# Every other weight load of the last stage begun by ScalarE on its own DMA queue

## The chip, the cores and the metric

The kernel runs on one core of one Trainium2 chip. The core has TensorE (PE in the profile), VectorE (DVE), ScalarE (ACT), GpSimd (POOL) and SyncE (SP), and 16 DMA engines that move data between HBM and the on-chip memory. Every engine runs its own instruction stream, in order, and the streams meet only at semaphores. The metric is device time in microseconds (us) of one execution; a DMA is begun by an instruction in the stream of some engine, and that engine's stream goes on when the instruction is done, not when the data has landed.

## The reference, cut to what matters

One transformer layer in float32 for 256 tokens of width 2048. What runs before the mixture of experts (a linear recurrence, a windowed attention, the routing) is not touched by the change. The part that counts here is this:

```python
    for e in range(N_EXPERTS):                      # 32 experts, top-2 per token
        hdn = jax.nn.silu(t @ w1[e]) * (t @ w3[e])  # w1, w3: 2048 x 512
        out = out + combine[:, e:e + 1] * (hdn @ w2[e]).astype(F32)   # w2: 512 x 2048
...
        h = h + hier_moe(rmsnorm(h, g_moe[i]), ...)
        pe = rmsnorm(p[i] @ w_ple[i], g_ple[i])
        gate = jax.nn.sigmoid((rmsnorm(h, g_pg[i]) @ w_pg[i]).astype(F32) + b_pg[i].astype(F32))  # w_pg: 2048 x 2048
        h = h + (gate * pe.astype(F32)).astype(h.dtype)
```

## The kernel before

**Experts.** The 32 experts are done in quads of four, with 32 gathered tokens each, so that four experts fill the 128 rows of TensorE. All their weights come from HBM once. The first 16 experts are finished one after the other; for the last 16 (the "open" experts, four quads q = 0 to 3) only the products with w1 and w3 and the first quarter of the columns of w2 are done expert by expert. Their weights come in a ring of 12 places of 1 MB each.

**The last stage.** The other columns of w2 are done in pieces i = 1 to 3 of 512 output columns each, so that the gate's product with w_pg can begin on the first 512 columns of h while the others are still being made. For a piece i, TensorE does for every quad q: `gate_unit` (eight units u in all, the product of 512 finished columns of h with four rows-blocks of w_pg, of piece i - 1), `w2_piece(i, q)` (four k, each against one load of w2), and `scatter_piece(i, q - 1)`, which adds the quad's rows to their tokens. After the last quad come `scatter_piece(i, 3)`, gate unit 7 and `turn_piece(i)`, the transposes of the new 512 columns. After piece 3 follow nine `out_unit` (L2392), which end in the stores.

**The 64 loads of the stage.** `piece_loads()` lists them in the order in which they are needed; I number them 0 to 63. 0 to 3 are the four blocks of w_pg for piece 0; then for i = 1, 2, 3 come 16 loads of w2 (q by q, k by k: 4 to 19, 24 to 39, 44 to 59) and four of w_pg (20 to 23, 40 to 43, 60 to 63). Each is 1 MB: one of w_pg has rows of 8 KB, one of w2 rows of 2 KB. `PLACED[load]` gives each load one of 15 places (the ring's 12 and three more in dead buffers) and the value of the semaphore `open_used` from which that place is free; TensorE counts `open_used` up by one after the last product with each loaded MB. Before, SP begins all 64, one after the other, each after a wait on `open_used` (L605 for w2, L613 for w_pg), after it has begun the loads of the open experts (L524, and L596 for the first columns of w2).

**ScalarE in the stage.** It copies each finished w2 product out of PSUM (`copy_y`, L992), which `scatter_piece` waits for, copies half of each transposed piece (L1013, which the next gate unit waits for), and sums squares (L1017). For the open experts it copies and applies the activation (L996, L1002). Its stream had no DMA in this stage.

The order of the waits on ScalarE before is this:

```python
            def copy_y(i, q):
                m = OPEN_QUADS * i + q
                act.wait_ge(open_used, w2_used(i, q, 3))
                if m >= 2:
                    act.wait_ge(piece_ps, m - 1)
                act.activation(Ys[:, m % 2, :], ps[:, 4 + m % 2, :], ACT.Copy).then_inc(y_copied, 1)
```

Of the kernel before, what the change touches and what calls it, by code (L numbers as in the profile page):

```python
# [51 lines left out]
QUAD = 4  # L52
# [6 lines left out]
OPEN_QUADS = 4  # L59
FULL_QUADS = QUADS - OPEN_QUADS  # L60
FULL = FULL_QUADS * QUAD
OPEN = NE - FULL
W13_CHUNKS = 8
PIECES = 4
QUAD_PAIRS = 2 * W13_CHUNKS + 2
QUAD_CHUNKS = 2 * QUAD_PAIRS
# [97 lines left out]
def w2_used(i, q, k):  # L164

    if i == 0:
        return QUAD_CHUNKS * q + 4 * W13_CHUNKS + k + 1
    return OPEN_CHUNKS + 20 * (i - 1) + 4 * q + k + 1


def w_pg_used(i, kk):

    return OPEN_CHUNKS + 20 * i + 16 + kk + 1
# [11 lines left out]
def piece_loads():  # L185

    order = []
    for i in range(1, PIECES):
        w2_ = [("w2", i, q, k) for q in range(OPEN_QUADS) for k in range(4)]
        w_pg_ = [("w_pg", i - 1, kk, 0) for kk in range(4)]  # L190
        order += w_pg_ + w2_
    return order + [("w_pg", PIECES - 1, kk, 0) for kk in range(4)]


def place_pieces():


    free = {}
    pairs = OPEN_QUADS * QUAD_PAIRS
    for g in range(pairs - PAIRS, pairs):  # L200
        slot = slot_of(2 * g)
        free[slot] = (open_pair_used(g), g // PAIRS + 1)
        free[slot + 1] = (open_pair_used(g), OPEN_QUADS if g % QUAD_PAIRS >= 16 else 0)
    gathered = QUAD_CHUNKS * (OPEN_QUADS - 2) + 4 * W13_CHUNKS
    free[RING] = (gathered, 0)
    for late in (RING + 1, RING + 2):
        free[late] = (gathered + 1, 0)
    placed = {}
    for load in piece_loads():
        what, i, q, k = load  # L210
        place = min(free, key=lambda s: (free[s][0], s))
        after, uses = free[place]
        placed[load] = (place, after, uses + 1)
        free[place] = (w2_used(i, q, k) if what == "w2" else w_pg_used(i, q), uses + 1)
    return placed


PLACED = place_pieces()


def build(nc, x, p, positions, g_mix, w_in, conv_w, conv_b, w_a, b_a, w_i, b_i, lam, g_q, g_k, sinks,
          g_out_lru, g_out_attn, w_out, g_moe, w_rg, b_rg, w_re, b_re, w1, w3, w2,
          w_ple, g_ple, g_pg, w_pg, b_pg, out):
    with ExitStack() as ctx:
# [3 lines left out]
        def sem(name):  # L228
            return ctx.enter_context(nc.semaphore(name))
# [29 lines left out]
        def part(lo, n, *dims):  # L259
            v = area[:, lo:lo + n]  # L260
            if len(dims) == 2:
                return v.rearrange("p (a b) -> p a b", a=dims[0])
            if len(dims) == 3:
                return v.rearrange("p (a b c) -> p a b c", a=dims[0], b=dims[1])
            if len(dims) == 4:
                return v.rearrange("p (a b c d) -> p a b c d", a=dims[0], b=dims[1], c=dims[2])
            return v
# [67 lines left out]
        places = [ring[:, slot, :] for slot in range(RING)] + [part(0, CH), hs_flat[:, 0:CH], hs_flat[:, CH:2 * CH]]  # L335
# [13 lines left out]
        open_loaded = [sem(f"open_loaded{s}") for s in range(PLACES)]  # L349
        chunks_used, open_used = sem("chunks_used"), sem("open_used")  # L350
# [49 lines left out]
        w_pg_v = w_pg[0].rearrange("(k p) n -> p k n", p=P)  # L400
# [3 lines left out]
        w2_v = w2[0].rearrange("e (p k) n -> e p k n", k=4)  # L404

        def gain(j, k):

            return prmT[:, (80, 96)[j] + k:(80, 96)[j] + k + 1]
# [46 lines left out]
        def w_block(j, half, n):  # L455
            return ring[:, (pair_chunk(j) + 2 * n + half) % RING, :]
# [14 lines left out]
        def w_last(engine, j):  # L471
# [3 lines left out]
            engine.wait_ge(products_ps, PRODUCTS * (j + 1 + LRU_GROUPS) + 4)  # L475
            return w_block(j, 1, 0)

        block = ctx.enter_context(nc.Block())


        @block.sync
        def _(sp_q):
# [20 lines left out]
            for c in range(16):  # L503
                part_, n, cq = c // 8, c // 2 % 4, c % 2
# [78 lines left out]
            for g in range(OPEN_QUADS * QUAD_PAIRS):  # L583
                q, r = divmod(g, QUAD_PAIRS)
# [8 lines left out]
                else:  # L593
                    e = FULL + QUAD * q
# [2 lines left out]
                                       w2_v[e:e + QUAD, :, 2 * (r - 16) + half, 0:512].rearrange("e p n -> p e n")  # L597
                                       ).then_inc(open_loaded[slot + half], 16)

            def w2_piece_load(i, q, k):  # L600

                place, after, _ = PLACED["w2", i, q, k]
                e = FULL + QUAD * q
                sp_q.wait_ge(open_used, after)
                sp_q.dma_start(places[place].rearrange("p (e n) -> p e n", e=QUAD),  # L605
                               w2_v[e:e + QUAD, :, k, 512 * i:512 * i + 512].rearrange("e p n -> p e n")
                               ).then_inc(open_loaded[place], 16)

            def w_pg_load(i, kk):

                place, after, _ = PLACED["w_pg", i, kk, 0]
                sp_q.wait_ge(open_used, after)
                sp_q.dma_start(places[place], w_pg_v[:, 4 * i + kk, :]).then_inc(open_loaded[place], 16)  # L613

            for what, i, q, k in piece_loads():
                if what == "w2":
                    w2_piece_load(i, q, k)
                else:
                    w_pg_load(i, q)

            for u, (t, at, width, _) in enumerate(OUT_UNITS):
                sp_q.wait_ge(out_ready, u + 1)
                sp_q.dma_start(out_v[:, t, at:at + width], z[:, t, at:at + width]).then_inc(out_stored, 16)
# [75 lines left out]
        def _(act):  # L699
# [283 lines left out]
            with act.Else():  # L983
                act.nop()

            def copy_y(i, q):

                m = OPEN_QUADS * i + q
                act.wait_ge(open_used, w2_used(i, q, 3))
                if m >= 2:  # L990
                    act.wait_ge(piece_ps, m - 1)
                act.activation(Ys[:, m % 2, :], ps[:, 4 + m % 2, :], ACT.Copy).then_inc(y_copied, 1)  # L992

            for j in range(OPEN):
                act.wait_ge(open_used, QUAD_CHUNKS * (j // QUAD) + W13_CHUNKS * (j % QUAD + 1))
                act.activation(H13, ps[:, 0, :].rearrange("p (m k) -> p k m", k=4), ACT.Copy).then_inc(open_h13, 1)  # L996
                if j % QUAD == 0:
                    act.wait_ge(open_g_ps, j // QUAD + 1)
                    act.activation(Gs[:, j // QUAD, :, :], ps[:, 3, 0:T].rearrange("p (t q) -> p t q", t=NT), ACT.Copy
                                   ).then_inc(open_g, 1)  # L1000
                act.wait_ge(open_h13T, j + 1)
                act.activation(SL, ps[:, 2, 0:8 * SLOTS].rearrange("p (k s) -> p k s", k=4)[:, :, 0:SLOTS], ACT.Silu  # L1002
                               ).then_inc(open_silu, 1)
                if j % QUAD == QUAD - 1:
                    copy_y(0, j // QUAD)

            for i in range(PIECES):
                if i:
                    for q in range(OPEN_QUADS):
                        copy_y(i, q)  # L1010
                act.wait_ge(turn_ps, 2 * i + 1)
                for kk in range(2):
                    act.activation(hT_pieces[:, i % 2, kk, :], ps[:, 2, T * kk:T * kk + T], ACT.Copy,  # L1013
                                   scale=gain(1, 4 * i + kk)).then_inc(turn_act, 1)
                for t in range(NT):
                    act.wait_ge(ss_ready, 1 + NT * i + t)
                    act.activation(junk_piece, h[:, t, 512 * i:512 * i + 512], ACT.Square,  # L1017
                                   accum_out=pieces[:, 0, t, i:i + 1]).then_inc(ss_ready, 1)
            for u, (t, at, width, _) in enumerate(OUT_UNITS):
                piece = z[:, t, at:at + width]  # L1020
                act.wait_ge(z_ready, u + 1)
                act.activation(piece, piece, ACT.Sigmoid).then_inc(gate_ready, 1)
# [720 lines left out]
        def _(pe_):  # L1743
# [569 lines left out]
            def in_place(what, i, q, k):  # L2313
                place, _, uses = PLACED[what, i, q, k]
                pe_.wait_ge(open_loaded[place], 16 * uses)
                return places[place]
# [149 lines left out]
```

## Time and profile before

| | us |
|---|---|
| median of three timed runs (1341.5 to 1343.38) | 1343.05 |
| the profiled execution, its own time | 1340.9 |
| its span, first to last instruction | 1338.8 |
| TensorE busy in the span | 1056.8 (79%) |
| ScalarE busy in the span | 173.3 (13%) |
| share of the chain that ended last: DMA / TensorE | 48% / 47% |

Times inside the profile are counted from the span's start. An instruction that begins a DMA is shown on its engine with a q (SPq, ACTq): its duration is the time for which the engine's stream stood at it, and "to landing" is the time from its start until its semaphore told that all the data had arrived. A piece of the chain "DMA ring<-in_w" is such a flight on which the next step waited.

### The profile page before, as it was taken

The page shows a single profiled execution, that of the slowest core. Times are in us where ns is not written, and L with a number is a line of the kernel's source. Part 1 is how long each engine was busy: PE and PEld are TensorE (multiplying, and loading weights), DVE is VectorE, ACT ScalarE, POOL GpSimd, SP SyncE. Part 2 cuts the span into 40 slices and gives each one's busy share as a digit, 9 for nine tenths or more (in the row PEclk, how much of TensorE's full clock was granted, in tenths as well). Part 3 has the DMA queues.
Part 4 walks back from the last instruction along what each step waited for, and adds up shares of the span by engine and source line. Part 5 has one row for each costly group of instructions (what it writes and reads, how often), then busy time and mean ns, then how long its engine had stood idle before and what let it go on. Part 6 is the DMA issues. An engine that isn't in the chain of part 4 may idle for free.

```text
span 1338.8 us, 13874 instructions
## 1 busy us (share of the span) xinstructions
PE 1056.8 (79%) x5946; PEld 488.9 (37%) x5946; DVE 390.4 (29%) x528; ACT 173.3 (13%) x336; POOL 33.9 (3%) x42
## 2 busy tenths in 40 slices
PE   8999999999957787665766765667566557899998
PEld 4458886446422233222222222223232212233333
DVE  1778857955412212211121220000000000111116
ACT  1211417113100110000000000000000000110112
POOL 0111000000000020000000000000000000000000
PEclk9999999999988988888888887877887877899999
DMA  9453436387999999999999999999999999999991
GB/s 351 140 198 118 150 134 251 135 297 287 409 418 430 434 426 426 429 428 429 428 432 429 426 424 429 415 426 426 416 428 415 427 427 409 388 397 389 394 346 63
DMA packets 89468, 476.13 MB, mean 356 GB/s; under 512 B 10096, under 2 KB 10496, under 8 KB 67904
## 3 DMA queue, kind: packets, MB, share of 16 engines
q1 hardware_dynamic: 83312, 471.88, 86.5%
q0 software_dynamic: 560, 2.88, 0.6%
q10 hardware_dynamic: 5536, 0.47, 0.4%
q8 instruction: 49, 0.80, 0.2%
q14 instruction: 11, 0.09, 0.0%
HBM read 473.12 MB, written 2.10 MB: 355 GB/s over the span
## 4 chain that ended last, share of the span: by engine, by line
DMA 48%; PE 47%; DVE 2%; SPq 1%; issue 1%; ACT 0%; POOL 0%; DVEq 0%
DMA ring<-in_w 48%; PE ps L1817 7%; PE ps L2199 6%; PE ps L2005 6%; PE ps L2374 4%; PE ps L2279 4%; PE ps L1790 4%; PE ps L2334 3%; PE ps L1771 2%; PE ps L2392 2%; PE ps L2165 2%; PE ps L2347 1%; PE ps L2158 1%; SPq L605 1%; SPq L524 1%
## 5 line engine op out<-in xcount | busy, mean ns | idle before, releaser
L2279 PE MATMUL ps<-ring,area 128*32 128x512 f32 x1024 | 165.4, 800 | 124.6 <-DMA ring<-in_w 124.6
L2199 PE MATMUL ps<-ring,area 128*32 128x512 f32 x976 | 146.6, 720 | 112.0 <-DMA ring<-in_w 112.0
L1547 DVE TENSOR_TENSOR h<-ps,h 128x2048 f32<-128x2048 f32 x32 | 73.3, 2292 | 287.9 <-PE ps L2165 287.9
L2279 PEld LDWEIGHTS ps<-ring,area 128*32 128x32 f32 x1024 | 43.3, 139 | 232.2 <-issue 232.2
L2199 PEld LDWEIGHTS ps<-ring,area 128*32 128x32 f32 x976 | 31.4, 121 | 207.8 <-issue 207.5
L1602 DVE TENSOR_TENSOR hT<-area,ps 128x128 f32<-128x128 f32 x16 | 4.6, 289 | 316.6 <-ACT area L1002 316.6
L2158 PE MATMUL ps<-area,hs 128*128 128x128 f32 x512 | 64.3, 279 | 0.6 <-DVE area L1528 0.6
L2158 PEld LDWEIGHTS ps<-area,hs 128*128 128x128 f32 x512 | 59.6, 192 | 10.7 <-issue 10.7
L2334 PE MATMUL ps<-ring,hT 128*32 128x512 f32 x472 | 57.5, 619 | 7.2 <-DMA ring<-in_w 4.4
L2243 PE MATMUL ps<-ring,area 128*32 128x512 f32 x496 | 56.5, 595 | 8.2 <-DMA ring<-in_w 8.2
L1817 PE MATMUL ps<-ring 128*128 128x256 f32 x256 | 56.9, 381 | 0.0
L2374 PE MATMUL ps<-ring,area 128*128 128x512 f32 x112 | 52.0, 597 | 2.0 <-ACT area L1013 2.0
L1817 PEld LDWEIGHTS ps<-ring 128*128 128x128 f32 x256 | 48.2, 190 | 6.5 <-issue 0.3
L2005 PE MATMUL ps<-ring,hs 128*128 128x512 f32 x112 | 49.5, 593 | 0.0
L950 ACT ACTIVATE area<-ps 128x512 f32<-128x512 f32 x16 | 9.6, 597 | 295.9 <-PE ps L2199 295.9
L996 ACT ACTIVATE area<-ps 128x512 f32<-128x512 f32 x16 | 9.6, 597 | 293.6 <-PE ps L2279 293.6
L2165 PE MATMUL ps<-area 32*128 32x512 f32 x256 | 44.0, 764 | 0.0
L1817 PE MATMUL ps<-ring,hT 128*128 128x256 f32 x192 | 42.7, 381 | 0.0
L1817 PEld LDWEIGHTS ps<-ring,hT 128*128 128x128 f32 x192 | 36.2, 190 | 5.5 <-issue 0.8
L1700 DVE TENSOR_TENSOR area<-ps,area 128x512 f32<-128x512 f32 x16 | 11.1, 692 | 75.6 <-PE ps L2374 75.6
L2347 PE MATMUL ps<-hT 128*128 128x512 f32 x64 | 32.1, 632 | 0.7 <-ACT hT L992 0.7
L1771 PE MATMUL ps<-ring,hT 128*128 128x512 f32 x64 | 31.0, 642 | 1.1 <-DVE hT L1048 1.1
(334 smaller groups left out, 1086.4 us busy)
## 6 DMA issues: line engine op xcount, KB each, us to landing
ring<-in_w SPq DMA_DIRECT2D x126, 2048.0 KB, 20.9
ring<-in_w SPq DMA_DIRECT2D x63, 1024.0 KB, 14.7
ring<-in_w SPq DMA_DIRECT2D x14, 4096.0 KB, 25.2
ring<-in_w_in SPq DMA_DIRECT2D x28, 1024.0 KB, 11.0
ring<-in_w_out SPq DMA_DIRECT2D x16, 1024.0 KB, 9.6
ring<-in_w_pg SPq DMA_DIRECT2D x11, 1024.0 KB, 14.5
area<-in_w SPq DMA_DIRECT2D x2, 2048.0 KB, 14.9
hs<-in_w SPq DMA_DIRECT2D x4, 1024.0 KB, 14.6
```

Of the source, the lines that this page charges most:

```text
L1547: dve.tensor_tensor(h[:, t, :], ps[:, bank:bank + 4, :].rearrange("p b n -> p (b n)"), h[:, t, :], ALU.add).then_inc(acc_done, 1)
L1771: ins = mm(ps[:, 2 + 2 * g + t, :], hT[:, k, P * t:P * t + P], w[:, k % 4, :], start=(k == 0), stop=(k == KD - 1))
L1790: ins = mm(ps[:, IN_BANKS[i], :], y[:, kk, :], w[:, 512 * kk:512 * kk + 512], start=(kk == 0), stop=(kk == 7))
L1817: ins = mm(out_, y[:, kk, :], w[:, kk, :], start=(opens and kk == 0), stop=(kk == 7), skip_group_check=not opens)
L2005: ins = mm(ps[:, bank, :], y[:, kk, :], w[:, 512 * kk:512 * kk + 512], start=(first and kk == 0), stop=(kk == 3), skip_group_check=not first)
L2158: ins = mm(ps[:, bank, P * (k % 4):P * (k % 4) + P], hs[:, t, k, :], SEL[:, t, :], start=(t == 0), stop=(t == NT - 1))
L2165: ins = mm(ps[:, bank + g, :], G[SLOTS * g:SLOTS * g + SLOTS, t, :], YG[SLOTS * g:SLOTS * g + SLOTS, :], start=True, stop=True)
L2199: ins = mm(ps[SLOTS * g:SLOTS * g + SLOTS, 0, :], XG[:, b, k, SLOTS * e:SLOTS * e + SLOTS], s[:, D_EXP * kk:D_EXP * kk + D_EXP], start=(k ...
L2243: ins = mm(ps[SLOTS * g:SLOTS * g + SLOTS, 3, :], HDN[:, k, :], s[:, 512 * g:512 * g + 512], start=(k == 0), stop=(k == 3))
L2279: ins = mm(ps[SLOTS * g:SLOTS * g + SLOTS, 0, :], XG[:, b, k, SLOTS * e:SLOTS * e + SLOTS], s[:, D_EXP * kk:D_EXP * kk + D_EXP], start=(k ...
L2334: ins = mm(ps[SLOTS * e:SLOTS * e + SLOTS, 4 + m % 2, :], HDNs[:, QUAD * q + e, k, :], rows[:, 512 * e:512 * e + 512], start=(k == 0), sto ...
L2374: ins = mm(ps[:, u % 2, :], hT_pieces[:, i % 2, kk, P * t:P * t + P], rows[:, 512 * n:512 * n + 512], start=(kk == 0), stop=(kk == 3))
```

## The change

The 64 loads are dealt out in turn. SP begins the even numbers, each after its own wait as before. ScalarE begins the odd numbers on its own DMA queue. `loads_between(first, last)` stands at several places in ScalarE's stream and begins those odd loads whose places come free at a count of `open_used` above `first` and up to `last`, each after a wait for that count. The places are: ahead of the copy in `copy_y` (all whose places come free before that copy's own wait ends; for i = 0 a wider stretch), ahead of the copies of the transposed piece (those freed by gate unit 7), and between the open experts (where no load falls). What each load moves, its place, its count and its semaphore stay as they were.

```diff
+        def piece_load(queue, load):
+
+            what, i, q, k = load
+            place = PLACED[load][0]
+            if what == "w2":
+                e = FULL + QUAD * q
+                queue.dma_start(places[place].rearrange("p (e n) -> p e n", e=QUAD),
+                                w2_v[e:e + QUAD, :, k, 512 * i:512 * i + 512].rearrange("e p n -> p e n")
+                                ).then_inc(open_loaded[place], 16)
+            else:
+                queue.dma_start(places[place], w_pg_v[:, 4 * i + q, :]).then_inc(open_loaded[place], 16)
...
-            for what, i, q, k in piece_loads():
-                if what == "w2":
-                    w2_piece_load(i, q, k)
-                else:
-                    w_pg_load(i, q)
+            for load in piece_loads()[0::2]:
+                sp_q.wait_ge(open_used, PLACED[load][1])
+                piece_load(sp_q, load)
...
+            def loads_between(first, last):
+
+                for load in piece_loads()[1::2]:
+                    if first < PLACED[load][1] <= last:
+                        act.wait_ge(open_used, PLACED[load][1])
+                        piece_load(act, load)
+
             def copy_y(i, q):
 
                 m = OPEN_QUADS * i + q
+                loads_between(w2_used(i, q, 0) - (W13_CHUNKS + 1 if i == 0 else 1), w2_used(i, q, 3))
                 act.wait_ge(open_used, w2_used(i, q, 3))
...
             for j in range(OPEN):
+                if j % QUAD:
+                    used = QUAD_CHUNKS * (j // QUAD) + W13_CHUNKS * (j % QUAD)
+                    loads_between(used - W13_CHUNKS, used)
...
                     for q in range(OPEN_QUADS):
                         copy_y(i, q)
+                if i:
+                    loads_between(w2_used(i, OPEN_QUADS - 1, 3), w_pg_used(i - 1, 3))
                 act.wait_ge(turn_ps, 2 * i + 1)
```

The instructions of TensorE, VectorE and GpSimd keep their order. ScalarE's stream from the last open expert into piece 1 stood like this before (the two L992 are `copy_y` of quads 2 and 3 of the first columns; "hT" is the buffer that holds them here):

```order
L992 ACTIVATE hT<-ps 128x512 [waits piece_ps,open_used]
L996 ACTIVATE area<-ps 128x512 [waits open_used]
...
L996 ACTIVATE area<-ps 128x512 [waits open_used]
L1002 ACTIVATE area<-ps 128x128 [waits open_h13T]
L992 ACTIVATE hT<-ps 128x512 [waits piece_ps,open_used]
L1013 ACTIVATE area<-ps,prmT 128x256 [waits turn_ps]
L1013 ACTIVATE area<-ps,prmT 128x256
L1017 ACTIVATE area,pieces<-h 128x512 [waits ss_ready] x2
L992 ACTIVATE hT<-ps 128x512 [waits piece_ps,open_used] x4
```

In the changed kernel the same place reads as follows (L995 is `copy_y`, L1002 and L1008 the open expert's copy and activation, L1021 the copy of the transposed piece; L488 begins a load of w_pg, L484 one of w2):

```order
L488 DMA hs<-in_w_pg 128x2048 [waits open_used]
L995 ACTIVATE hT<-ps 128x512 [waits piece_ps,open_used]
L1002 ACTIVATE area<-ps 128x512 [waits open_used]
...
L1002 ACTIVATE area<-ps 128x512 [waits open_used]
L1008 ACTIVATE area<-ps 128x128 [waits open_h13T]
L488 DMA ring<-in_w_pg 128x2048 [waits open_used]
L484 DMA ring<-in_w 128x4x512 [waits open_used] x5
L995 ACTIVATE hT<-ps 128x512 [waits piece_ps,open_used]
L1021 ACTIVATE area<-ps,prmT 128x256 [waits turn_ps]
L1021 ACTIVATE area<-ps,prmT 128x256
L1025 ACTIVATE area,pieces<-h 128x512 [waits ss_ready] x2
```

Load 1 now stands ahead of the copy of quad 2, an open quad earlier than the rest, and six loads (3, 5, 7, 9, 11, 13) stand ahead of the copy of quad 3.

Further on, at the end of piece 1, the changed stream of ScalarE is this (loads 27 and 29 ahead of the last copy, 31 and 33, into the buffers area and hs, ahead of the copies of the transposed piece):

```order
L484 DMA ring<-in_w 128x4x512 [waits open_used] x2
L995 ACTIVATE hT<-ps 128x512 [waits piece_ps,open_used]
L484 DMA area<-in_w 128x4x512 [waits open_used]
L484 DMA hs<-in_w 128x4x512 [waits open_used]
L1021 ACTIVATE area<-ps,prmT 128x256 [waits turn_ps]
L1021 ACTIVATE area<-ps,prmT 128x256
```

Before, no DMA stood between these; at the end of piece 2 it is the same with loads 47, 49 and 51, 53.

## Rows read from the trace of the kernel before

**Rows 1.** Stretches: busy us (count) of PE, PEld, DVE, ACT, POOL; clock; DMA; GB/s.

```profile
820.00:1130.00 310.00, 197.58 (x1291) 76.77 (x1290) 12.84 (x35) 15.03 (x35) 0.62 (x1) 0.80 1.01 421
1130.00:1157.50 27.50, 20.60 (x93) 6.34 (x93) 3.84 (x7) 2.87 (x8) 0.00 (x0) 0.88 1.03 400
1157.50:1305.00 147.50, 143.32 (x600) 54.97 (x600) 21.72 (x34) 12.87 (x28) 0.00 (x0) 0.99 1.02 383
```

**Rows 2.** The chain that ended last, 1140 to 1263: start, us, what.

```profile
1140.97 14.53 DMA ring<-in_w
...
1157.47 8.91 PE ps L2374 x16
1166.39 3.57 PE ps L2334 x32
...
1210.86 7.07 PE ps L2374 x16
...
1247.87 14.53 DMA ring<-in_w
```

**Rows 3.** Waits of PE, 1158 to 1306: who for whom, us, times, longest.

```profile
PE ps L2334 <- DMA ring<-in_w: 1.2, 2, 0.9
```

**Rows 4.** SP's single DMA issues: start, us, then line, tile, count.

```profile
211.52 0.51 SPq L485 DMA_DIRECT2D ring<-in_w_out  x1
212.08 4.27 SPq L485 DMA_DIRECT2D ring<-in_w_out  x1
...
1162.77 2.58 SPq L605 DMA_DIRECT2D ring<-in_w  x1
```

**Rows 5.** Start of issue to landing: L605 from 1150 to 1175; L485 from 209 to 222.

```profile
DMA to landing us min/median/max: 14.2/14.5/16.1
...
DMA to landing us min/median/max: 5.2/12.7/17.1
```

**Rows 6.** ScalarE's timeline at 269 to 282: its second small load there, and what follows.

```profile
269.72 11.40 ACTq L883 DMA_DIRECT2D area<-in_w_re  x1
281.22 0.63 ACT L892 ACTIVATE area<-h 128x512 f32<-128x512 f32 x1 [25.89 <-issue]
```

**Rows 7.** DMA packets and queues, 1132.1 to 1134: packets, MB, share; GpSimd's load.

```profile
DMA packets 97, 0.79 MB, mean 414 GB/s; under 512 B 1, under 2 KB 1, under 8 KB 1
...
q1 hardware_dynamic: 49, 0.39, 49.5%
q0 software_dynamic: 48, 0.39, 49.4%
...
area<-in_b_pg POOLq DMA_DIRECT2D x1, 1024.0 KB, 9.5
```

**Rows 8.** ScalarE's timeline: start, us, line, tile, count, idle before and releaser.

```profile
1129.83 0.28 ACT L1002 ACTIVATE area<-ps 128x128 f32<-128x128 f32 x1 [1.20 <-PE ps L2310]
1135.85 0.60 ACT L992 ACTIVATE hT<-ps 128x512 f32<-128x512 f32 x1 [5.74 <-PE ps L2334]
...
1198.77 0.84 ACT L1013 ACTIVATE area<-ps,prmT 128x256 f32<-128x256 f32 x2 [6.88 <-PE ps L2360]
...
1250.30 0.84 ACT L1013 ACTIVATE area<-ps,prmT 128x256 f32<-128x256 f32 x2 [6.88 <-PE ps L2360]
```

**Rows 9.** TensorE's timeline: the first product of gate unit 0.

```profile
1142.04 1.10 PE L2374 MATMUL ps<-area 128*128 128x512 f32 x2 [1.02 <-ACT area L1013]
```

**Rows 10.** Landings of loads begun at 1117.29, 1123.27, 1124.33, and 1181.83 and 1235.45 (both 21.5).

```profile
ring<-in_w SPq DMA_DIRECT2D x1, 1024.0 KB, 14.9
...
hs<-in_w_pg SPq DMA_DIRECT2D x1, 1024.0 KB, 16.4
...
ring<-in_w_pg SPq DMA_DIRECT2D x1, 1024.0 KB, 20.4
...
ring<-in_w SPq DMA_DIRECT2D x1, 1024.0 KB, 21.5
```

**Rows 11.** A stretch in which loads of w2 alone are moved; columns as rows 1.

```profile
1200.00:1230.00 30.00, 29.82 (x116) 11.53 (x116) 3.54 (x6) 2.13 (x6) 0.00 (x0) 1.00 1.05 387
```

More of the change, by code:

```diff
@@ L598, in _ @@
                                        ).then_inc(open_loaded[slot + half], 16)
[L600 to L613, printed above, removed]
-            for what, i, q, k in piece_loads():
-                if what == "w2":
-                    w2_piece_load(i, q, k)
-                else:
-                    w_pg_load(i, q)
+            for load in piece_loads()[0::2]:
+                sp_q.wait_ge(open_used, PLACED[load][1])
+                piece_load(sp_q, load)
             for u, (t, at, width, _) in enumerate(OUT_UNITS):
```

## The prediction, made before the changed kernel ran

> **What bounds the kernel now.** I read the stretches first [rows 1]. Up to 1130 the open experts run at the pace of their weights: DMA is full at 421 GB/s and TensorE works 198 of 310 us. From 1157.5 to 1305 TensorE is busy 143 of 147.5 us at a granted clock of 0.99 while DMA is full as well, at 383 GB/s. So the stage begins bound by DMA and goes on bound by both. The chain of what ended last shows the handover [rows 2]: at 1155.5 TensorE starts on a load that has just landed (14.53 us after its issue at 1140.97), and from 1157.47 the chain is TensorE's own products, broken once by a landing at 1262.4. The list of TensorE's waits says the same in a sum: 1.2 us for DMA in all of 1158 to 1306 [rows 3].
>
> Then SP's single issues [rows 4]. A load of w2 holds SP for 2.58 us, though nothing is left to wait for: its place has been free for some time. That is the queue pushing back. A load lands 14.5 us after its issue began [rows 5], and w2 moves at 387 GB/s [rows 11], so 1.05 million bytes take 2.71 us; the issue ends 14.5 - 2.58 = 11.9 us before the landing, which is 4.4 transfers. From an empty queue it looks the same: at 209 five loads with the same 2 KB rows go in at about half a us each (the fifth is the one at 211.52), and the sixth holds SP for 4.27 us. A queue thus takes about 4.4 loads of w2 and makes its engine stand for more. On SP nobody minds. ScalarE stood once like this: its load at 269.72 held it 11.40 us, and its next activation came right behind [rows 6].
>
> **The change, part by part.** Bytes, places and free counts are the same, so DMA's total work is unchanged. What moves is who stands at a full queue, and in which order loads arrive.
>
> *The issues themselves.* 32 issues at about 0.5 us [rows 4] are some 16 us of ScalarE's stream, which is busy 12.9 of 147.5 us [rows 1]. Those ahead of a copy wait for counts that come up to two products before the copy's own, so they lie under TensorE's products; I take 0. Without that cover it would be 0.5 us at each of three piece ends, 1.5 in all.
>
> *Load 1 goes early.* It is begun ahead of quad 2's copy, some 80 us before, while DMA is the bound. Loads of w_pg landed at 1139.7 and, two later, at 1144.7 [rows 10], so one takes 2.5 us; quad 3 comes that much later, and SP's list is that much shorter afterwards. ScalarE's last activation of the open experts moves from 1129.8 [rows 8] to 1132.3, and the last load of the first w2 columns from 1117.29 + 14.9 = 1132.2 [rows 10] to 1134.7. By itself this costs nothing at 1157, where the same bytes must have arrived.
>
> *Six issues ahead of quad 3's copy.* This is the term that decides. At 1132.4 ScalarE begins 3, 5, 7, 9, 11 and, when quad 3's last product is counted, 13. The first is one of w_pg, then come five of w2: by the 4.4 of above, 13 cannot go in until about 0.6 of load 5 has left. How long that takes follows from how two queues share. GpSimd's 1 MB load shows it: between 1132.1 and 1134 its queue and SP's moved 48 and 49 packets, 414 GB/s together [rows 7]. They take turns packet by packet. So ScalarE's loads jump ahead of SP's backlog, and 8 KB packets of w_pg get four times the bytes of 2 KB ones. Data on an empty queue starts within 5.2 - 2.7 = 2.5 us of the issue [rows 5]; I take 1.5, with the rest for the completion. From 1134 on DMA has to move: the rest of the first w2 columns 0.7, GpSimd's load 2.5, loads 3, 0 and 2 at 2.5 each, 0.65 of load 5 (1.8) and the packets of load 4 that alternate with it (0.8). Sum 13.3, so 13 is in at 1147.3. Quad 3's copy, at 1135.85 before [rows 8], comes 11.5 later.
>
> From that copy to gate unit 0 it was 1142.04 - 1135.85 = 6.2 us [rows 8, 9] (scatter, addition to h, transposes, their copies); so the gate starts at 1153.5. Two gate units take 7.07, one w2 piece 3.57 [rows 2]; by then loads 4 to 7 are there. The first w2 piece of the stage ends at 1164.1 instead of 1157.47: **+6.7**. Of the 11.5, 4.8 are swallowed by waits for DMA that stood there before. The gate products after 1157.47 took 8.91 instead of 7.07 [rows 2], with a granted clock of 0.88 in the stretch before [rows 1]; that price of 1.8 moves to the restart after the longer stop, and I set one against the other.
>
> *What comes back.* With TensorE 6.7 us later the 1.2 us of later waits for DMA [rows 3] fall away: **-1.2**.
>
> *Two issues ahead of the turned piece's copies.* At the end of pieces 1 and 2, loads 31, 33 and 51, 53 stand ahead of copies on which TensorE waits directly. Held behind them in the queue are 25, 27, 29 (45, 47, 49). Load 25 lands at 1181.83 + 21.5 = 1203.3, load 45 at 1257.0 [rows 10]; 0.7 of them are through at 1202.5 and 1256.2, against copies at 1198.77 and 1250.30 [rows 8]. If TensorE came as early as before it would lose 3.7 and 5.9 us there. Being 6.7 late already, it loses nothing more. So these are a floor and no further term: if the first hold is shorter, they take over.
>
> *Order of arrival.* 9 and 11 overtake 6 and 8 by at most a load or two; at 1164 everything needed has landed, and later the two queues go level. 0, at most 2.7.
>
> Sum +6.7 - 1.2 = **+5.5 us**. The profiled execution took 1340.9, 2.15 under the median of 1343.05; 5.5 on each gives 1346.4 and 1348.5. I predict the median, 1348.5.
>
> **A rule that says otherwise.** The row: two queues together moved 414 GB/s [rows 7], no more than the 419 that 2.5 us for one load of w_pg means [rows 10]. The Trainium skill, "DMA: Bandwidth & Descriptors", section "Issuing engines are not separate DMA queues", says that DMAs from several engines run on the same 16 DMA engines, and that starting them from more engines saves only the time to start them. The trace agrees on the rate; by that rule alone the sum would be 0, the case "no hold" below.
>
> **The rivals.**
>
> *No hold.* ScalarE's queue takes all six. For it: ScalarE's second small load got in [rows 6] after 11.4 us although its first landed only later, so its queue may be deeper than SP's. Against: SP's five and then 4.27 [rows 4]. Then the copy is at 1139, 3 later, inside the 4.8 of swallowed waits; 0.6 to 2 for loads overtaken, less 1.2: about 1343.5, the same.
>
> *One stock for both queues.* Then ScalarE stands behind SP's full backlog at every issue. Each of the six waits for one transfer of SP's and one of its own, 5 x 5.4 + 5 = 32 us: copy at 1164, gate at 1170, w2 piece done at 1181, so +23.5 - 1.2 - 1.8 = +20.5, 1363.5. For it: the hold of 11.40 at 269.72 [rows 6]. Against: SP itself was not standing then. The same skill page, section "Queues, rings and completion order", says that SP and ACT own a ring each but no descriptor generator of their own; no row here shows a hold across queues.
>
> *Faster.* A w2 MB takes 2.71 us and one of w_pg 2.5, so 2 KB packets cost 0.21 us per load. If packets of two queues overlap where one queue's don't, and there is no hold, the eight w2 loads up to 1157 come 1.7 us sooner and the 1.2 us of waits go: 1340.2. Against it: 414 GB/s is no gain, but that was with 8 KB packets. It decides if w2 alone on two queues passes about 415 GB/s.
>
> **How the numbers follow.** Hold at ScalarE's own queue 0.58, no hold 0.20, one stock 0.12, faster 0.10. A measurement of this kernel tells about 0.2%, 2.7 us, from no change. The hold's own range is 1345 to 1353: the floor at piece 2, 5.9 less 1.2 and a short first hold, against load 5 wholly landed and the clock's 1.8 on top. An eighth of it falls under 2.7 us. Slower: 0.51 + 0.12 = 0.63; same 0.07 + 0.19 = 0.26; faster 0.11. The range of 1341 to 1358 leaves out the stock of both and most of the faster case, 0.2 together.
>
> **What would show it.** In the changed profile: load 13's issue on ACTq lasting 7 us or more with the copy at L995 behind it at about 1147; gate unit 0 at 1153 rather than 1142; no wait of TensorE for DMA from 1160 on; DMA at 383 to 400 GB/s on two queues. The prediction is wrong if ScalarE's issues all take 0.5 us, if w2 moves at over 410 GB/s, or if ScalarE's issues stand while its own queue is short.

## The result, and the profile after

The changed kernel takes 1352.56 us (median of 6 runs, 1350.31 to 1353.65), against 1342.96 for the kernel before in the same rounds (6 runs, 1341.5 to 1343.87). The ratio is 1.0075, with a 95% interval of 1.0063 to 1.0087: 9.6 us slower. Its profiled execution took 1352.48, with a span of 1350.7, which is 11.9 over the span of before (1338.8). That profile of before lies 2.1 under its median, so an account from profile to profile has 11.9 to explain, and the medians have 9.6.

The stretches first; the columns are as in [rows 1].

```profile
1130.00:1157.50 27.50, 10.01 (x46) 3.46 (x47) 1.58 (x3) 0.87 (x2) 0.18 (x1) 0.64 1.04 398
1157.50:1305.00 147.50, 144.46 (x608) 55.96 (x610) 20.95 (x33) 13.07 (x29) 0.00 (x0) 0.98 1.02 382
1200.00:1230.00 30.00, 28.98 (x121) 11.61 (x120) 5.62 (x9) 3.36 (x8) 0.00 (x0) 1.00 1.05 388
```

In the 27.5 us of the handover TensorE is busy for 10.0 instead of 20.6, and its granted clock is 0.64 instead of 0.88. The rate of DMA is that of before within 2 GB/s in each of them: 388 GB/s for w2 on two queues (third row) against 387 on one [rows 11].

ScalarE's timeline, one instruction at a time, at that place (L488 begins load 3, the five L484 load 5, 7, 9, 11 and 13, L995 is the copy of quad 3), and at the end of piece 1 (loads 31 and 33, then the copies of the turned piece):

```profile
1131.09 0.35 ACTq L488 DMA_DIRECT2D ring<-in_w_pg  x1
1131.47 0.45 ACTq L484 DMA_DIRECT2D ring<-in_w  x1
1131.96 0.52 ACTq L484 DMA_DIRECT2D ring<-in_w  x1
1132.52 4.94 ACTq L484 DMA_DIRECT2D ring<-in_w  x1
1137.50 8.21 ACTq L484 DMA_DIRECT2D ring<-in_w  x1
1145.75 5.30 ACTq L484 DMA_DIRECT2D ring<-in_w  x1
1151.15 0.60 ACT L995 ACTIVATE hT<-ps 128x512 f32<-128x512 f32 x1 [19.79 <-issue]
...
1209.46 0.37 ACTq L484 DMA_DIRECT2D area<-in_w  x1
1211.17 0.37 ACTq L484 DMA_DIRECT2D hs<-in_w  x1
1212.47 0.84 ACT L1021 ACTIVATE area<-ps,prmT 128x256 f32<-128x256 f32 x2 [6.88 <-PE ps L2368]
```

Three issues go in at about half a microsecond each, then three stand for 4.94, 8.21 and 5.30. Nothing in the program holds them but the queue: the counts of `open_used` that loads 9, 11 and 13 wait for are those after the last w1 and w3 product and after quad 3's second and fourth w2 products, and TensorE was through with these at 1129.2, by 1134.5 and at 1139.5. The copy starts right behind, at 1151.15 instead of 1135.85 [rows 8]. At the end of piece 1 the same kind of issue takes 0.37.

The issues of loads 3, 5 and 7, with the us to landing in the last column, show what the queue was full of:

```profile
ring<-in_w_pg ACTq DMA_DIRECT2D x1, 1024.0 KB, 11.2
...
ring<-in_w ACTq DMA_DIRECT2D x1, 1024.0 KB, 17.6
...
ring<-in_w ACTq DMA_DIRECT2D x1, 1024.0 KB, 22.5
```

So load 3 landed at 1142.3, load 5 at 1149.05 and load 7 at 1154.46. Load 11 went in at 1145.7, after load 3 had landed, and load 13 at 1151.05, 2.0 after load 5: ScalarE's queue has four loads in it each time that it lets the engine go on (at 1137.5 these are 3, 5, 7 and 9, none of them landed).

TensorE's waits from 1130 to 1320 (us in all, times, longest), and the chain that ended last (start, us, what; L2342 is a w2 piece, L2355 the scatter, L2368 the transposes, L2382 a gate unit, L2400 an output unit):

```profile
PE ps L2355 <- ACT hT L995: 12.3, 1, 12.3
PE ps L2342 <- DMA ring<-in_w: 3.1, 1, 3.1
```

```profile
1119.62 17.82 DMA ring<-in_w
1137.57 1.97 PE ps L2342 x8
1139.54 6.17 ACTq L484
1145.75 5.30 ACTq L484
1151.15 0.60 ACT hT L995
1151.80 3.79 PE ps L2355 x4
...
1160.01 9.45 PE ps L2382 x16
1169.46 3.57 PE ps L2342 x32
1173.03 7.07 PE ps L2382 x16
...
1212.47 0.85 ACT area L1021 x2
...
1264.01 0.85 ACT area L1021 x2
```

Followed along the chain, TensorE's lateness reads like this. The copy is 15.3 late: quad 3 ended 3.7 later (1139.54 against 1135.8), and the hold goes on for 11.6 after that. (It began before: load 11 stood from 1137.50, and the chain's 6.17 is what was left of its 8.21. So by these rows the copy would have come no sooner with quad 3 on time.) From the copy to the first gate product it takes 8.86, not 6.19 [rows 8, 9], so gate unit 0 is 18.0 late. The two gate units and the first w2 piece then take 13.0 us (9.45 and 3.57), where they took 15.4 with their waits for DMA (1142.04 to 1157.47): at the piece's end TensorE is 15.6 late (1173.03 against 1157.47). The next two gate units take 7.07 instead of 8.91 [rows 2], which leaves 13.7, and 13.7 it is at both turned copies (1212.47 and 1264.01 against 1198.77 and 1250.30 [rows 8]). At the end it is 11.9; of the 1.8 that come back, 1.2 are the waits for DMA of [rows 3], which are gone.

### The profile page after: what moved, and what is told of

The parts are those of the page before. It is cut to its first block, busy times and chain, and to the rows that moved or that the text cites. A ratio compares the mean times of both kernels' runs of the same rounds, so it can differ in the third digit from the quotient of the medians.

```text
span 1350.7 us, 13874 instructions
## 1 busy us (share of the span) xinstructions
PE 1061.0 (79%) x5946; PEld 491.3 (36%) x5946; DVE 390.3 (29%) x528; ACT 173.2 (13%) x336; POOL 33.9 (3%) x42
## 4 chain that ended last, share of the span: by engine, by line
PE 50%; DMA 44%; SPq 2%; DVE 2%; issue 1%; ACTq 1%; ACT 1%; POOL 0%; DVEq 0%
DMA ring<-in_w 43%; PE ps L1825 7%; PE ps L2382 6%; PE ps L2207 6%; PE ps L2013 6%; PE ps L2287 4%; PE ps L2342 4%; PE ps L1798 4%; PE ps L1779 2%; PE ps L2355 2%; PE ps L2400 2%; PE ps L2173 2%; PE ps L2166 1%; SPq L608 1%; ACTq L484 1%
## 5 line engine op out<-in xcount | busy, mean ns | idle before, releaser
L2287 PEld LDWEIGHTS ps<-ring,area 128*32 128x32 f32 x1024 | 43.6, 140 | 233.0 <-issue 232.9
L2207 PEld LDWEIGHTS ps<-ring,area 128*32 128x32 f32 x976 | 31.3, 121 | 202.5 <-issue 202.1
L2342 PE MATMUL ps<-ring,hT 128*32 128x512 f32 x472 | 55.0, 603 | 5.8 <-DMA ring<-in_w 3.1
L2382 PE MATMUL ps<-ring,area 128*128 128x512 f32 x112 | 51.9, 596 | 2.0 <-ACT area L1021 2.0
L1002 ACT ACTIVATE area<-ps 128x512 f32<-128x512 f32 x16 | 9.6, 597 | 294.8 <-PE ps L2287 294.8
L2355 PE MATMUL ps<-hT 128*128 128x512 f32 x64 | 33.7, 659 | 12.3 <-ACT hT L995 12.3
L2251 PEld LDWEIGHTS ps<-ring,area 128*32 128x32 f32 x496 | 16.7, 114 | 42.9 <-issue 41.8
```

The source lines that it names most:

```text
L2207: ins = mm(ps[SLOTS * g:SLOTS * g + SLOTS, 0, :], XG[:, b, k, SLOTS * e:SLOTS * e + SLOTS], s[:, D_EXP * kk:D_EXP * kk + D_EXP], start=(k ...
L2251: ins = mm(ps[SLOTS * g:SLOTS * g + SLOTS, 3, :], HDN[:, k, :], s[:, 512 * g:512 * g + 512], start=(k == 0), stop=(k == 3))
L2287: ins = mm(ps[SLOTS * g:SLOTS * g + SLOTS, 0, :], XG[:, b, k, SLOTS * e:SLOTS * e + SLOTS], s[:, D_EXP * kk:D_EXP * kk + D_EXP], start=(k ...
L2342: ins = mm(ps[SLOTS * e:SLOTS * e + SLOTS, 4 + m % 2, :], HDNs[:, QUAD * q + e, k, :], rows[:, 512 * e:512 * e + 512], start=(k == 0), sto ...
L2355: ins = mm(ps[:, 6 + t, :], Gs[:, q, t, :], Ys[:, m % 2, :], start=(q == 0), stop=(q == OPEN_QUADS - 1))
L2382: ins = mm(ps[:, u % 2, :], hT_pieces[:, i % 2, kk, P * t:P * t + P], rows[:, 512 * n:512 * n + 512], start=(kk == 0), stop=(kk == 3))
```

## The experiments

All times are medians. Theory H: ScalarE stands at its own full queue, and the copies behind it come late. Theory O: loads on the emptier queue overtake those that are needed first, wherever the copies stand. The two other rivals on record are tested along the way. Experiments 1 to 4 are set against 1342.56 for the kernel before (13 runs), 5 to 7 against 1342.24 (19 runs). Lines in an experiment can differ by a few from those of the changed kernel; the names in the rows tell which they are.

**1. Only three issues ahead of the copy.** Loads 9, 11 and 13 move behind the copies of the first turned piece.

```diff
-                loads_between(w2_used(i, q, 0) - (W13_CHUNKS + 1 if i == 0 else 1), w2_used(i, q, 3))
+                loads_between(w2_used(i, q, 0) - (W13_CHUNKS + 1 if i == 0 else 1),
+                              w2_used(i, q, 3) - (5 if m == OPEN_QUADS - 1 else 0))
...
                                    scale=gain(1, 4 * i + kk)).then_inc(turn_act, 1)
+                if i == 0:
+                    loads_between(w2_used(0, OPEN_QUADS - 1, 3) - 5, w2_used(0, OPEN_QUADS - 1, 3))
```

> ScalarE begins only loads 3, 5 and 7 ahead of quad 3's copy and 9, 11 and 13 right behind the copies of the first turned piece; all else as in the change. Theory of the held copy: in the changed kernel 3, 5 and 7 went in at 0.35 to 0.52 us each and the holds of 4.9, 8.2 and 5.3 us stood on 9, 11 and 13, so the copy comes at 1140 to 1142 instead of 1151.15 and the time falls to 1343 to 1347. Rival, order of arrival (the early load, and odd loads that overtake SP's): the first five loads share DMA as before, so the time stays at 1350 or above.

Measured: 1347.48 (1346.24 to 1349.84), ratio 1.0044 [1.0031, 1.0057], 4.9 over before and 5.1 under the change. TensorE's waits and ScalarE's timeline at the end of piece 1 (L1022 is the turned copy, L2385 a gate unit, L2345 a w2 piece):

```profile
PE ps L2385 <- ACT area L1022: 6.5, 3, 4.5
...
PE ps L2345 <- DMA ring<-in_w: 4.2, 3, 2.1
```

```profile
1198.49 1.69 ACTq L484 DMA_DIRECT2D area<-in_w  x1
1200.21 5.21 ACTq L484 DMA_DIRECT2D hs<-in_w  x1
1205.48 0.84 ACT L1022 ACTIVATE area<-ps,prmT 128x256 f32<-128x256 f32 x2 [10.85 <-issue]
```

The 12.3 us wait for quad 3's copy is gone, and half of the loss with it. What remains comes for the most part from the hold, which has moved to the turned copies, now that TensorE comes early enough to meet it (1.69 and 5.21 where the change itself has 0.37 and 0.37): TensorE is 2.8 late when it ends the last gate unit ahead of the first of them (1201.04 against 1198.29) and 8.6 late two gate units behind it (1215.87 against 1207.29). The 4.2 us for loads are no more than the kernel before has over the same stretch, 1130 to 1320:

```profile
PE ps L2334 <- DMA ring<-in_w: 4.4, 4, 1.6
```

**2. The late copy alone.** The kernel before, with SP beginning all 64 loads; ScalarE makes 15 copies that nobody needs ahead of quad 3's.

```diff
+                if m == OPEN_QUADS - 1:
+                    for _ in range(15):
+                        step(act.activation(junk_piece, hT_flat[:, 0:512], ACT.Copy))
                 if m >= 2:
                     act.wait_ge(piece_ps, m - 1)
```

> The kernel before, SP begins all loads; ScalarE does 15 idle copies of 128x512 one after the other ahead of quad 3's copy (some 11 us, the length of the hold). No load moves. Theory of the held copy: a late copy alone costs what the change costs: copy at about 1147, waits for DMA swallow about 4.8, the slow clock after the stop takes 2 to 5 back, 1349 to 1353. Rival, order of arrival: the late copy hides in the waits for DMA and costs little, 1343 to 1346.

Measured: 1346.54 (1342.65 to 1348.37, 8 runs), ratio 1.0029 [1.0018, 1.0040]: +4.0. Its profiled execution is the slowest of the eight, 7.5 over the profiled one of before. The copy starts at 1147.72, and TensorE waits for it as in the change (L2350 is the scatter):

```profile
PE ps L2350 <- ACT hT L995: 10.6, 1, 10.6
```

A late copy costs by itself, with no DMA on ScalarE, but less than H expected. Of its 11.9 us of lateness the idle copies make 9.9; quad 3 ended 1.9 later in this execution. From profile to profile it agrees with the change: 11.9 late gives +7.5, 15.3 late gives +11.9, some 4 swallowed both times (4.4 and 3.4). By the medians it does not quite (+4.0 and +9.6). Some of the change's loss may not be the copy's; these runs do not settle it, with an interval of +2.4 to +5.4 here.

**3. VectorE makes the copies.** The change, but quad 3's copy and those of the first turned piece are VectorE's, while ScalarE stands.

```diff
+                if m == OPEN_QUADS - 1:
+                    return
...
+            dve.wait_ge(open_used, w2_used(0, OPEN_QUADS - 1, 3))
+            dve.wait_ge(piece_ps, OPEN_QUADS - 2)
+            dve.tensor_copy(Ys[:, 1, :], ps[:, 5, :]).then_inc(y_copied, 1)
```

> All issues as in the change, but VectorE makes quad 3's copy and both copies of the first turned piece in ScalarE's place, so that nobody waits for ScalarE while it stands. Theory of the held copy: ScalarE stands as long as before (12 us and more), the copy comes at about 1140, the time is 1343 to 1347. Rival, order of arrival: loads arrive as in the change, so 1350 or above.

Measured: 1347.85 (1346.35 to 1350.19), ratio 1.0046 [1.0033, 1.0059]: +5.3, 4.7 under the change. ScalarE still stands at five loads of w2, and the chain that ended last no longer goes through it there but at the end of piece 1 (1.47 us ahead of the last copy, then these ahead of L1023, the turned copy):

```profile
1133.07 19.03 ACTq L484 DMA_DIRECT2D ring<-in_w  x5
```

```profile
1200.32 4.66 ACTq L484
...
1205.02 0.85 ACT area L1023 x2
```

The 19.03 us for which ScalarE stands are off the chain; what costs is the work that stands behind a held issue. Taken away in another way than in experiment 1, the first hold is worth the same (4.7 and 5.1), and the same floor takes over.

**4. No load of ScalarE's until the queues are level.** SP begins loads 0 to 14 and the even ones after, ScalarE the odd ones from 15.

```diff
-            for load in piece_loads()[0::2]:
+            for load in piece_loads()[0:15] + piece_loads()[16::2]:
...
-                for load in piece_loads()[1::2]:
+                for load in piece_loads()[15::2]:
```

> SP begins loads 0 to 14 and every even one from 16, ScalarE the odd ones from 15; no issue of ScalarE stands ahead of quad 3's copy and no load goes early. Theory of the held copy: nothing is held before 1158, so 1343 if the issues ahead of the turned pieces' copies go in freely, and 1346 to 1349 if the floor of 3.7 and 5.9 us that the prediction put there is real. Rival, order of arrival: 15, 17 and 19 overtake SP's backlog of 8 to 14 and TensorE waits for those: 1345 to 1350 with waits for DMA between 1160 and 1200.

Measured: 1347.8 (1346.46 to 1348.96), ratio 1.0042 [1.0029, 1.0055]: +5.2, with no copy of ScalarE's held. TensorE's waits, then the timelines of ScalarE and of SP, then the us to landing of SP's load 11 and ScalarE's load 15:

```profile
PE ps L2342 <- DMA ring<-in_w: 9.4, 3, 3.6
```

```profile
1156.69 2.09 ACTq L484 DMA_DIRECT2D ring<-in_w  x2
...
1167.32 0.37 ACTq L484 DMA_DIRECT2D ring<-in_w  x1
...
1157.05 4.56 SPq L484 DMA_DIRECT2D ring<-in_w  x1
...
1166.87 5.21 SPq L484 DMA_DIRECT2D ring<-in_w  x1
```

```profile
ring<-in_w SPq DMA_DIRECT2D x1, 1024.0 KB, 23.4
...
ring<-in_w ACTq DMA_DIRECT2D x1, 1024.0 KB, 9.9
```

The chain that ended last goes through SP's load 11:

```profile
1152.42 23.37 DMA ring<-in_w
...
1175.83 1.93 PE ps L2342 x8
```

This is O by itself. Load 15 is begun at 1156.69 and has landed at 1166.6; load 11, needed first and begun 4.3 us earlier, lands at 1175.8 and holds TensorE up (load 11 had landed at 1166.3 before). Of the three waits the longest, 3.6, is for quad 3's last load at 1137; the other two, 2.3 and 3.55, are the ones that cost. At 1166.2 TensorE is where it was before (1166.19 against 1166.32), and at the first turned copy it is 9.3 late (1208.09 against 1198.77), more than the waits because the products around them ran slow (the scatter took 3.43 us for 1.91). SP alone has the first 15 loads here, which the change deals to both queues, so this is not the price of the order in the change itself. The run also settles one rival: ScalarE's issue at 1167.32 takes 0.37 while SP stands 5.21 at its own, so there is no stock that the two queues share.

**5. No turned copy behind a full queue.** Experiment 1, and the two loads at the end of pieces 1 and 2 move behind the turned copies as well.

```diff
-                if i:
-                    loads_between(w2_used(i, OPEN_QUADS - 1, 3), w_pg_used(i - 1, 3))
                 act.wait_ge(turn_ps, 2 * i + 1)
...
+                else:
+                    loads_between(w2_used(i, OPEN_QUADS - 1, 3), w_pg_used(i - 1, 3))
```

> As e1_three_first, and loads 31, 33, 51 and 53 stand right behind the copies of the turned pieces instead of ahead of them, so no hold of ScalarE stands ahead of a copy that TensorE waits for; odd loads still arrive on ScalarE's queue. Theory now: three prices of which the largest shows: the held copy of quad 3, the held copies of the turned pieces (4.4 us at piece 1 in e1), and loads that overtake. Without both holds only the overtaking is left, at most one load: 1343 to 1345.5. Rival: the overtaking is the price in e1 and e3 and the hold at the turned piece only stood in its shadow: 1346.5 to 1348.5 as in e1.

Measured: 1345.47 (1342.78 to 1347.08, 9 runs), ratio 1.0026 [1.0016, 1.0036]: +3.2. TensorE's waits (L1020 is the turned copy):

```profile
PE ps L2345 <- DMA ring<-in_w: 5.0, 3, 3.0
...
PE ps L2385 <- ACT area L1020: 2.0, 2, 1.0
```

The waits for the turned copies are back at 1.0 each, which is what they are in the change. The 5.0 us for loads are hardly more than the 4.4 of the kernel before over the same stretch (experiment 1), so they do not account for the loss. This execution took 1342.91, 2.6 under the median of the nine, and in its chain the last copies of pieces 1 and 2 still come 1.24 and 1.54 us behind a held issue. So the 3.2 us of the median are measured, but what makes them up is not shown.

**6. How much lateness is free.** Experiment 2 with `range(7)`: 7 copies instead of 15.

> The kernel before with 7 idle copies of 128x512 on ScalarE ahead of quad 3's copy, 4.6 us, instead of 15. If the waits for DMA up to 1157 swallow about 4.8 us, as the prediction has it, this costs nothing: 1342 to 1343.5. If a late copy is paid from the first microsecond (4.0 us for the 10.6 of e2): 1344 to 1346.

Measured: 1341.7 (1340.15 to 1343.55, 11 runs), ratio 1.0001 [0.9992, 1.0010]. The copy starts at 1138.52, 2.7 later than before (7 copies are 4.6 us, but quad 3 ended sooner in this execution), and TensorE waits 5.3 us for it at no cost:

```profile
PE ps L2350 <- ACT hT L995: 5.3, 1, 5.3
```

Its restart (the first two gate units, L2377) is as slow as that of the change, which comes after a stop of 12.3: 8.87 us from the copy to the gate, then

```profile
1147.39 9.31 PE ps L2377 x16
```

What pays for it are waits for DMA that fall away: TensorE waits for no load behind the copy. Past this the lateness is paid for nearly in full: the eight copies more of experiment 2 (5.3 us) cost 4.5 us, +4.0 there against -0.5 here.

**7. Load 1 back on SP.** The change, but load 1, which stood ahead of quad 2's copy, is begun by SP.

```diff
-            for load in piece_loads()[0::2]:
+            for load in piece_loads()[0:2] + piece_loads()[2::2]:
...
-                for load in piece_loads()[1::2]:
+                for load in piece_loads()[3::2]:
```

> The change, but SP begins load 1 in its old turn, so no load goes early; ScalarE's six issues ahead of quad 3's copy stay. If the early load costs nothing, as the prediction has it, 1351.5 to 1353.5. If the 2.5 us by which it delays quad 3 are paid in full, because the late copy has already used up what could swallow them, 1349 to 1351.

Measured: 1352.26 (1351.42 to 1352.84), ratio 1.0079 [1.0065, 1.0093], 0.3 from the change. The early load costs nothing, quad 3 ends as late without it (1139.6), and the hold stands:

```profile
PE ps L2355 <- ACT hT L995: 12.7, 1, 12.7
```

## Why the prediction came out as it did

The direction, the mechanism and the place were right; 9.6 us came in place of 5.5, inside the range. The upper end of the range of the hold, 1353, was worked out from the two things that then came: load 5 wholly landed, and a price of the clock on top. From profile to profile the terms are these: the copy 15.3 late instead of 11.5, 4.8 swallowed as forecast, a restart that costs 5.0 and gives back 1.8 instead of nothing net, and 1.8 that come back instead of 1.2. That is 11.9 where the sum had 5.5. Step by step:

- **The issues themselves, 0, and load 1, 0.** Both hold: 0.35 to 0.52 us for an issue into a queue with room, and experiment 7 for load 1.
- **Six issues ahead of quad 3's copy.** The right term, mis-sized. Load 13 was to be in at 1147.3 and was in at 1151.05. The schedule of the transfers was good: from 1143 to 1152 ScalarE's queue and SP's moved 857 and 851 packets, in turns as forecast, and loads 5 and 7 landed 5.4 us apart, two loads' time at 2.71, so that 0.65 of load 5 had left by about 1147 (an estimate from these landings). What failed is the count of 4.4 loads: load 13 went in 2.0 us after load 5 had landed whole, and already the third load of w2, load 9, stood for 4.94 us, where a count of 4.4 would have let it in at once.
- **Where quad 3 ends.** Predicted 2.5 later, measured 3.7. Its last load was to land at 1134.7 and landed at 1137.4, after 17.8 us instead of 14.9 [rows 10]. Load 1, to which the prediction put the lateness, is not the reason, since it is as large without it (experiment 7). Nor are ScalarE's loads shown to be: the same flight took 18.3 us in experiment 4, where ScalarE had begun none yet, and 15.0 in experiments 3 and 5, where it had. It differs between executions with SP alone as well (15.0 in experiment 2, 16.6 in experiment 6), and in the change it lies under the hold.
- **4.8 of waits for DMA swallowed.** Right. The two gate units and the w2 piece took 15.4 before, and without a wait, at a granted clock of 1.00, they take 10.6 (7.07 and 3.57). Experiment 6 supports it: 2.7 late costs nothing. With the restart and what comes back later, 3.4 us are swallowed in all in the change, 4.4 in experiment 2.
- **The clock, set one against the other.** This failed. Stretches of the change, columns as in [rows 1]: the stop, the scatter and transposes after it, the first two gate units, the next two:

```profile
1140.00:1151.80 11.80, 0.00 (x1) 0.00 (x1) 0.00 (x0) 0.60 (x1) 0.00 (x0) 0.50 1.04 389
1151.80:1160.00 8.20, 5.75 (x12) 2.75 (x13) 2.16 (x4) 1.79 (x5) 0.00 (x0) 0.50 1.06 388
1160.00:1169.40 9.40, 9.39 (x18) 3.89 (x18) 0.69 (x1) 0.38 (x2) 0.00 (x0) 0.75 0.99 363
...
1173.10:1180.00 6.90, 6.90 (x16) 2.82 (x16) 0.69 (x1) 0.59 (x1) 0.00 (x0) 1.00 1.03 375
```

  The granted clock falls to its lower level in the stop, stays at 0.50 through the scatter and the transposes, and is back at 1.00 only by the second pair of gate units. The restart costs 2.7 us from copy to gate (8.86 against 6.19) and 2.4 in the first two gate units (9.45 against 7.07 for the next two): 5.0 in all, against the 1.8 that it gives back. Net some 3 us that the sum lacks. It is not a matter of the longer stop: after 5.3 us (experiment 6) the restart costs 4.9.
- **What comes back, -1.2.** 1.8 between the second turned copy and the end.
- **The floor at the turned copies.** Right that it adds nothing to the change (0.37 for each issue there) and takes over when the first hold is gone (experiments 1 and 3). In experiment 1 the copies come at 1205.48 and 1259.41, where the prediction had 1202.5 and 1256.2: 3 us more at both, as at the first hold.
- **Order of arrival, 0, at most 2.7.** Undersized as a price by itself, at least in another dealing of the loads: 5.2 us in experiment 4. (The 3.2 us of experiment 5 are not traced to it.) In the change it can't be seen as a wait, because TensorE is 13.7 us late and everything has landed.

The three prices (the late copy, 4.0 in experiment 2; the held turned copies, 4.9 and 5.3 in experiments 1 and 3, where they are the longest waits; the overtaken loads, 5.2 in experiment 4) do not add up to a sum: with the first hold in place the two others show no wait at all.

The rivals: *no hold* falls with the three long issues, *one stock* with experiment 4, *faster* with 388 against 387 GB/s. On this last point the rule of the Trainium skill that the prediction set beside the trace ("DMA: Bandwidth & Descriptors", section "Issuing engines are not separate DMA queues") is borne out; by that rule alone the change would have cost nothing, and the 9.6 us are what it leaves out, the stream of the issuing engine above all.

Open: why ScalarE's queue held already its third load of w2 (behind one of w_pg) when SP's had taken five from empty [rows 4]; and how the 9.6 us of the median split between the late copy and the overtaken loads, since experiment 2 gives one answer by profiles and another by medians; and what makes up the 3.2 us of experiment 5. That GpSimd begins the odd loads was not tried. No version here beats the kernel before.

## What to carry to other kernels

A DMA issue is cheap only while its queue has room: before loads are put into the stream of an engine that also computes, count how many of them fit, and let no more than those stand ahead of work that another engine waits for. A second queue adds no rate when DMA is full, but it changes the order in which loads land: a load begun on the emptier queue passes those that wait in the fuller one, so a list in order of need belongs on one queue. And a wait can vanish from the path for only part of its length (12.3 us of wait gone, 5.1 us gained in experiment 1), when the next one then comes to light; take all of them away at once to see what is left.

## What the runs showed of the hardware

- A queue with a load of w_pg and two of w2 in it held the next issue for 4.94 us, and each held issue ended with four loads of 1 MB in the queue, 2.0 us (load 13) and 3.4 us (load 11) after one had landed.
- A queue's load lands the sooner the less stands in its own queue: 9.9 us on ScalarE's queue against 23.4 on SP's in the same stretch of experiment 4.
- After the stop of 12.3 us TensorE worked on at a granted clock of 0.50 for 8 us more and needed 9.45 us for products that take 7.07 at 1.00. After a stop of 5.3 us (experiment 6) it was the same: 0.50 for 8 us more, then 9.31.
